# Where the float32 Strassen sums of the activations wait, and when their low parts are made, in a two-layer encoder trunk in split float32

## The chip, the cores and the metric

One core of one Trainium2 chip runs the whole program. The metric is device time in microseconds (us), from the start to the end of one launch; the kernel before takes 2497.34 us, the median of 3 runs (2496.92 to 2497.78).

## What is computed

Two requests (528 and 272 tokens of 1024 features, meta tokens included, 800 columns together) pass through a trunk of two layers with shared weights. Each layer is half a feed-forward block, a mixer, and half a feed-forward block again, so there are four feed-forward passes:

```python
def swiglu(x, w_gate, w_up, w_down):
    return (jax.nn.silu(x @ w_gate) * (x @ w_up)) @ w_down

for layer in range(DEPTH):
    h = h + 0.5 * swiglu(rms_norm(h, norm_ffn1[layer]), ...)
    hn = rms_norm(h, norm_mix[layer])
    h = h + (even_mixer(hn, ...) if layer % 2 == 0 else fourier_mixer(hn, ...))
    h = h + 0.5 * swiglu(rms_norm(h, norm_ffn2[layer]), ...)
return rms_norm(h, norm_final)[:, N_META:]
```

The width of the feed-forward block is 2816 = 22 tiles of 128. Everything is float32. The change touches only how the activations, silu(gate) * up, are prepared for the product with `w_down`.

## The kernel before

**Split products.** TensorE multiplies in the type fp32r. Each float32 operand is split: ScalarE writes a high part (`ACT.Copy` to fp32r), VectorE subtracts it from the float32 source and writes the low part, and TensorE adds three products, hi*hi, hi*lo and lo*hi. So every weight block and every activation form costs one ScalarE and one VectorE instruction, and needs its float32 source until the low part is there.

**Strassen's scheme.** A feed-forward pass (`f` = 0 to 3) works on 22 tiles `j`. Tiles 0 and 1 are made plainly. From tile 2 on, gate and up together are a 2x2 product in the Winograd form: seven products P1, P5, P6, P3, P7, P2, P4 (the order of `PRODUCTS`), each with one weight unit of 128x512 (`WEIGHT_OF`; A11, S1, S2, S4, S3, A12, A22, the S being sums that VectorE makes) and one form of the input (`FORM_OF`; B11, T1, T2, B22, T3, B21, N4). The input's two halves of tokens have `C` = `FFN_COLS[f]` columns each: 392 in pass 0, 400 in passes 1 and 2, 384 in pass 3. The tiles are grouped in `CHUNKS` = (4, 4, 4, 4, 6). After each of the first four chunks come two down groups (`g` = 0, 1; `down_group`): each is seven Strassen products again, of `w_down` blocks and of seven forms of the chunk's activations, and VectorE adds each product from PSUM to `h` (`down_adds`, L1464) before TensorE may reuse its bank. The last six tiles go down plainly.

**The forms of the activations.** A chunk has two pairs of tiles (k = 0, 1). The four quarters of a pair, B11 and B12 (from the even tile) and B21 and B22 (from the odd one), are products of `up` and `gate`; VectorE makes the sums T1 = B12 - B11, T3 = B12 - B22, T2 = B22 - T1, N4 = B21 - T2 (`act_sum`, L1429); ScalarE writes the high parts (`act_form_high`, L914), VectorE the low ones (`act_form_low`, L1439). The float32 forms `act32` and the low parts `act_lo` are the same memory: a low part takes the place of its own source. `ACT_AT` gives each form its place, for both. B22, T2 and T3 lie next to each other and are split by one instruction of 3x`C` columns, called "B22" in the code. B12 shares place 6 with N4.

**What sets the order.** Nothing is scheduled by a tool: each engine's program is written out in `ffn`, in steps between calls of `weights_to(n)`. On ScalarE such a call makes the high parts of all weight units up to n + 4, on VectorE the low parts up to n + 3 and the S sums up to n + 5. The engines meet at semaphores. TensorE (`down_group`) waits at each down product for the weight unit's low part (`w_ready`), in group 0 for the form's low parts of both pairs (`act_ready`), and for VectorE to have emptied the bank (`strassen_added`): P6 needs P1's add, P3 that of P5, P7 that of P6, P4 that of P7.

In the second pair of a chunk the quarters of the last tile come late. VectorE therefore makes the two halves of that tile's product apart (`product_half`): first B22, from which T3 and T2 follow, and later B21 and N4. In the kernel before, all of it but the low parts of B21 and N4 stands ahead of the first `down_adds` of group 0. The first pair's sums and low parts are made during the chunk's third tile (`odd` in the code, j % 4 == 2 within a chunk), the waits of which are in `ffn` of the `vector` block at L1634 to L1660.

## Time and profile before

| what | value |
|---|---|
| median of 3 runs | 2497.34 us (2496.92 to 2497.78) |
| the profiled execution | 2500.72 us |
| its span, first to last instruction | 2498.9 us |
| mean granted TensorE clock, share of full | 0.987 |
| TensorE matmul busy | 2404.6 us (96%) |
| VectorE busy | 1987.6 us (80%) |
| ScalarE busy | 1087.5 us (44%) |
| GpSimd busy | 80.0 us (3%) |
| DMA traffic | 169.68 MB, 68 GB/s |
| share of the chain that ended last | PE 76%, DVE 16%, issue 6%, ACT 1% |

PE is TensorE, PEld its weight loads, DVE VectorE, ACT ScalarE, POOL GpSimd, SP the engine that issues the DMAs. The profiled execution is one run; its own time stands 1.8 us above its span and 3.4 us above the median of the three timed runs. Busy shares are means over the whole program, so a stretch in which an engine is full can hide in them. Matmuls are pipelined, so one takes 0.34 us from start to end but the next starts 0.18 us after it.

### The profile page before, as it was taken

The page shows a single profiled execution, that of the slowest core. Times are in us where ns is not written, and L with a number is a line of the kernel's source. Part 1 is how long each engine was busy: PE and PEld are TensorE (multiplying, and loading weights), DVE is VectorE, ACT ScalarE, POOL GpSimd, SP SyncE. Part 2 cuts the span into 40 slices and gives each one's busy share as a digit, 9 for nine tenths or more (in the row PEclk, how much of TensorE's full clock was granted, in tenths as well). Part 3 has the DMA queues.
Part 4 walks back from the last instruction along what each step waited for, and adds up shares of the span by engine and source line. Part 5 has one row for each costly group of instructions (what it writes and reads, how often), then busy time and mean ns, then how long its engine had stood idle before and what let it go on. Part 6 is the DMA issues. An engine that isn't in the chain of part 4 may idle for free.

```text
span 2498.9 us, 36765 instructions
## 1 busy us (share of the span) xinstructions
PE 2404.6 (96%) x13364; PEld 2348.6 (94%) x13364; DVE 1987.6 (80%) x3664; ACT 1087.5 (44%) x2028; POOL 80.0 (3%) x86
## 2 busy tenths in 40 slices
PE   9999999999999999999999999999999999999998
...
DMA packets 92338, 169.68 MB, mean 68 GB/s; under 512 B 10624, under 2 KB 23296, under 8 KB 92032
## 3 DMA queue, kind: packets, MB, share of 16 engines
...
q14 instruction: 70, 0.57, 0.1%
...
## 4 chain that ended last, share of the span: by engine, by line
PE 76%; DVE 16%; issue 6%; ACT 1%; DMA 0%; POOL 0%; DVEq 0%; SPq 0%; POOLq 0%; ACTq 0%
PE banks L1904 13%; PE banks L1984 12%; PE banks L1985 12%; PE banks L1983 12%; PE banks L2056 6%; PE banks L2058 6%; PE banks L2057 6%; PE banks L2002 3%; PE banks L1897 3%; DVE w_lo L1215 3%; DVE act_lo L1439 2%; DVE act L1429 1%; DVE w_sum L1207 1%; DVE w_sum L1205 1%; PE banks L2185 1%
## 5 line engine op out<-in xcount | busy, mean ns | idle before, releaser
L1984 PE MATMUL banks<-xf_lo,w_hi 128*128 128x400 f32 (+2 forms) x2240 | 767.3, 343 | 0.0
L1983 PE MATMUL banks<-xf_hi,w_hi 128*128 128x400 f32 (+2 forms) x2240 | 764.7, 341 | 2.1 <-ACT p L1005 2.1
L1985 PE MATMUL banks<-xf_hi,w_lo 128*128 128x400 f32 (+2 forms) x2240 | 765.4, 342 | 0.0
L805 ACT ACTIVATE w_hi<-w_sum 128x512 fp32r<-128x512 f32 x464 | 288.1, 627 | 444.7 <-DVE w_sum L1199 170.6
L1983 PEld LDWEIGHTS banks<-xf_hi,w_hi 128*128 128x128 f32 x2240 | 420.4, 188 | 2.7 <-issue 2.7
L1985 PEld LDWEIGHTS banks<-xf_hi,w_lo 128*128 128x128 f32 x2240 | 422.5, 189 | 0.0
L1984 PEld LDWEIGHTS banks<-xf_lo,w_hi 128*128 128x128 f32 x2240 | 420.6, 188 | 0.0
L2056 PE MATMUL banks<-act_hi,w_hi 128*128 128x400 f32 (+2 forms) x896 | 315.3, 352 | 49.5 <-issue 33.2
L1215 DVE TENSOR_TENSOR w_lo<-raw,w_hi 128x512 fp32r<-128x512 f32 (+2 forms) x492 | 329.1, 676 | 17.2 <-ACT w_hi L805 17.0
L805 ACT ACTIVATE w_hi<-raw 128x512 fp32r<-128x512 f32 (+2 forms) x492 | 288.7, 599 | 111.6 <-PE banks L1904 72.4
L1215 DVE TENSOR_TENSOR w_lo<-w_sum,w_hi 128x512 fp32r<-128x512 f32 x464 | 319.0, 694 | 0.7 <-ACT w_hi L805 0.7
L2058 PE MATMUL banks<-act_hi,w_lo 128*128 128x400 f32 (+2 forms) x896 | 311.0, 347 | 0.0
L2057 PE MATMUL banks<-act_lo,w_hi 128*128 128x400 f32 (+2 forms) x896 | 310.8, 347 | 0.0
L1464 DVE SCALAR_TENSOR_TENSOR h<-banks,h 128x400 f32<-128x400 f32 (+4 forms) x624 | 249.3, 461 | 6.1 <-PE banks L2058 5.5
L2056 PEld LDWEIGHTS banks<-act_hi,w_hi 128*128 128x128 f32 x896 | 172.6, 193 | 62.9 <-issue 37.1
L2057 PEld LDWEIGHTS banks<-act_lo,w_hi 128*128 128x128 f32 x896 | 172.9, 193 | 0.1
L2058 PEld LDWEIGHTS banks<-act_hi,w_lo 128*128 128x128 f32 x896 | 172.6, 193 | 0.0
L1199 DVE TENSOR_TENSOR w_sum<-raw 128x512 f32<-128x512 f32 x112 | 77.4, 691 | 67.2 <-PE banks L1985 67.1
L914 ACT ACTIVATE act_hi<-act 128x400 fp32r<-128x400 f32 (+5 forms) x160 | 103.7, 658 | 49.7 <-DVE act L1429 37.1
L1439 DVE TENSOR_TENSOR act_lo<-act,act_hi 128x400 fp32r<-128x400 f32 (+5 forms) x160 | 115.3, 730 | 3.3
L997 ACT ACTIVATE g<-banks 128x400 f32<-128x400 f32 (+2 forms) x80 | 40.0, 500 | 162.5 <-PE banks L1985 162.5
L1019 ACT ACTIVATE up<-banks 128x400 f32<-128x400 f32 (+2 forms) x80 | 40.0, 500 | 160.2 <-PE banks L1985 160.2
...
## 6 DMA issues: line engine op xcount, KB each, us to landing
...
raw<-down_dram SPq DMA_DIRECT2D x128, 256.0 KB, 3.4
...
```

The costliest lines, as they stand in the source:

```text
L805: A.activation(w_hi[:, n % NS, 0:u.cols], source, ACT.Copy).then_inc(w_hi_done, 1)
L914: A.activation(act_hi[:, forms, k, 0:C], act32[:, forms, k, 0:C], ACT.Copy).then_inc(act_hi_done, 1)
L1215: V.tensor_tensor(w_lo[:, n % NS, 0:u.cols], source, as32(w_hi[:, n % NS, 0:u.cols]), ALU.subtract).then_inc(w_ready, 1)
L1439: V.tensor_tensor(act_lo[:, forms, k, 0:C], act32[:, forms, k, 0:C], as32(act_hi[:, forms, k, 0:C]), ALU.subtract).then_inc(act_ready, 1)
L1464: last = V.scalar_tensor_tensor(h[:, m, t:t + n], banks[:, bank, c0:c0 + n], 0.5, h[:, m, t:t + n], ALU.mult, ALU.add)
L1904: ins = M.matmul(banks[:, bank + half, 0:cols], a, b[:, half * cols:(half + 1) * cols], start=first and j == 0, stop=last and j == 2)
L1983: M.matmul(out, a_hi, b_hi, start=fresh and k == 0, stop=False, skip_group_check=True)
L1984: M.matmul(out, a_hi, b_lo, start=False, stop=False, skip_group_check=True)
L1985: ins = M.matmul(out, a_lo, b_hi, start=False, stop=k == KP - 1, skip_group_check=True)
L2056: M.matmul(out, a_hi, b_hi, start=fresh and k == 0, stop=False, skip_group_check=True)
L2057: M.matmul(out, a_hi, b_lo, start=False, stop=False, skip_group_check=True)
L2058: ins = M.matmul(out, a_lo, b_hi, start=False, stop=k == 1, skip_group_check=True)
```

## The change

The float32 forms get a table of places of their own, `ACT32_AT`: T1 now waits in place 5, T2 in place 6 (over B12, then under N4), while the high and low parts stay together in `ACT_AT`, T3 in place 4 and T2 in place 5. T2 is split by instructions of its own, and "B22" is B22 with T3 (2x`C` columns). The sum T2 waits for T3 now, N4 for both parts of T2. `n4`, a float32 form of the input, moves to places 0 to 3 of `act32`, and so the first product into them waits for `form_ready`. On VectorE the low part of a first pair's T1 is made a tile earlier, that of a second pair's T1 ahead of its B22; the low part of T2 follows its sum, and the up half, the B21 quarter, N4, and the low parts of B22 with T3, B21 and N4 are spread over the first down group.

```diff
@@ -110,13 +110,17 @@
 GROUPS = 2
-ACT_AT = {"B11": 0, "B21": 1, "T1": 2, "B22": 3, "T2": 4, "T3": 5, "N4": 6, "B12": 6}
+ACT_AT = {"B11": 0, "B21": 1, "T1": 2, "B22": 3, "T3": 4, "T2": 5, "N4": 6}
+ACT32_AT = {"B11": 0, "B21": 1, "B12": 6, "B22": 3, "T1": 5, "T3": 4, "T2": 6, "N4": 6}
...
-ACT_FORMS = ("B11", "T1", "B22", "B21", "N4")
+ACT_FORMS = ("B11", "T1", "T2", "B22", "B21", "N4")
 ACT_SUMS = ("T1", "T3", "T2", "N4")
...
+TAKEN_BY = {"B11": "T1", "T2": "T2", "B22": "T2", "B21": "N4"}
 N_PAIRS = CHUNK_AT[PLAIN_CHUNK] // 2
@@ -397,7 +401,7 @@
-    (_, n4) = scope([("before_n4", [P, WL + 2 * XF + AC + 4 * T], f32), ("n4", [P, KP, TH], f32)])
+    n4 = act32[:, 0:KP, 1, :]
     diag = plain_act_h32[:, 4, :]
@@ -905,13 +909,14 @@
             c = CHUNK_OF[j]
-            k, C, at = (j - CHUNK_AT[c]) // 2, FFN_COLS[f], ACT_AT[name]
+            k, C, at, source = (j - CHUNK_AT[c]) // 2, FFN_COLS[f], ACT_AT[name], ACT32_AT[name]
             if name in ("B11", "B21"):
...
             else:
-                act.wait_ge(act_summed, act_sum_at(f, c, k, "T2" if name == "B22" else name))
-            forms = slice(at, at + 3) if name == "B22" else slice(at, at + 1)
-            A.activation(act_hi[:, forms, k, 0:C], act32[:, forms, k, 0:C], ACT.Copy).then_inc(act_hi_done, 1)
+                act.wait_ge(act_summed, act_sum_at(f, c, k, "T3" if name == "B22" else name))
+            n = 2 if name == "B22" else 1
+            A.activation(act_hi[:, at:at + n, k, 0:C], act32[:, source:source + n, k, 0:C], ACT.Copy)\
+                .then_inc(act_hi_done, 1)
@@ -1024,6 +1029,7 @@
                     if t == 2 and split:
+                        act_form_high(J - 1, "T2")
                         act_form_high(J - 1, "B22")
@@ -1033,9 +1039,12 @@
                         if split:
+                            act_form_high(J, "T2")
                             act_form_high(J, "B22")
-                            weights_to(n0 + 7)
+                            for q in range(3):
+                                weights_to(DS[f][c][0] + q)
                             act_form_high(J, "B21")
+                            weights_to(DS[f][c][0] + 3)
                             act_form_high(J, "N4")
@@ -1399,7 +1408,9 @@
                 else:
-                    at = slice(ACT_AT["B21"], ACT_AT["B22"] + 1, 2) if t % 2 else slice(0, ACT_AT["B12"] + 1, 6)
+                    if j == LEAD:
+                        dve.wait_ge(form_ready, N_FORM * (f + 1))
+                    at = slice(ACT32_AT["B21"], ACT32_AT["B22"] + 1, 2) if t % 2 else slice(0, ACT32_AT["B12"] + 1, 6)
                     out, a, b = act32[:, at, t // 2, 0:C], two(up[:, 0:W]), two(gate[j % 2][:, 0:W])
@@ -1412,7 +1423,7 @@
                     dve.wait_ge(up1_done, J + 1)
-                V.tensor_tensor(act32[:, ACT_AT["B22" if half else "B21"], 1, 0:C], up[:, cols],
+                V.tensor_tensor(act32[:, ACT32_AT["B22" if half else "B21"], 1, 0:C], up[:, cols],
                                 gate[j % 2][:, cols], ALU.mult).then_inc(prod_half if half else prod_done, 1)
@@ -1424,20 +1435,24 @@
                     dve.wait_ge(act_summed, act_sum_at(f, c, k, b))
-                if name == "T3" and c == k == 0:
-                    dve.wait_ge(form_ready, N_FORM * (f + 1))
-                V.tensor_tensor(act32[:, ACT_AT[name], k, 0:C], act32[:, ACT_AT[a], k, 0:C],
-                                act32[:, ACT_AT[b], k, 0:C], ALU.subtract).then_inc(act_summed, 1)
+                if name == "T2":
+                    dve.wait_ge(act_summed, act_sum_at(f, c, k, "T3"))
+                if name == "N4":
+                    dve.wait_ge(act_hi_done, act_at(f, c, k, "T2"))
+                    dve.wait_ge(act_ready, act_at(f, c, k, "T2"))
+                V.tensor_tensor(act32[:, ACT32_AT[name], k, 0:C], act32[:, ACT32_AT[a], k, 0:C],
+                                act32[:, ACT32_AT[b], k, 0:C], ALU.subtract).then_inc(act_summed, 1)
...
                 dve.wait_ge(act_hi_done, act_at(f, c, k, name))
-                dve.wait_ge(act_summed, act_sum_at(f, c, k, {"B11": "T1", "T1": "T2"}.get(name, "N4")))
-                forms = slice(at, at + 3) if name == "B22" else slice(at, at + 1)
-                V.tensor_tensor(act_lo[:, forms, k, 0:C], act32[:, forms, k, 0:C], as32(act_hi[:, forms, k, 0:C]),
-                                ALU.subtract).then_inc(act_ready, 1)
+                if name in TAKEN_BY:
+                    dve.wait_ge(act_summed, act_sum_at(f, c, k, TAKEN_BY[name]))
+                n, source = 2 if name == "B22" else 1, ACT32_AT[name]
+                V.tensor_tensor(act_lo[:, at:at + n, k, 0:C], act32[:, source:source + n, k, 0:C],
+                                as32(act_hi[:, at:at + n, k, 0:C]), ALU.subtract).then_inc(act_ready, 1)
@@ -1616,6 +1631,7 @@
                     if j == LEAD:
+                        act_form_low(j - 2, "T1")
                         form_low(f, "N4" if f in EARLY else "T3")
@@ -1643,8 +1659,8 @@
                     if odd:
+                        act_form_low(j - 1, "T2")
                         act_sum(j - 1, J - 1, "N4")
-                        act_form_low(j - 1, "T1")
                     weights_to(n0 + 5)
@@ -1652,6 +1668,8 @@
                         V.tensor_tensor(g[:, 0:C], g[:, 0:C], r1, ALU.mult).then_inc(scaled, 1)
+                    if even:
+                        act_form_low(j - 1, "T1")
                     if odd:
@@ -1662,18 +1680,16 @@
                         act_sum(j, J, "T2")
-                        act_form_low(j, "T1")
-                        up_first(j, J)
-                        product_half(j, J, 0)
-                        act_sum(j, J, "N4")
-                        act_form_low(j, "B22")
+                        weights_to(n0 + 7)
+                        act_form_low(j, "T2")
                     elif last:
...
                 if split:
-                    last_tile = CHUNK_AT[c] + n_tiles - 1
+                    j = CHUNK_AT[c] + n_tiles - 1
+                    J = f * FF_TILES + j
                     for g in range(GROUPS):
@@ -1681,11 +1697,18 @@
                             if g == 0 and q == 2:
-                                act_form_low(last_tile, "B21")
-                            if g == 0 and q == 3:
-                                act_form_low(last_tile, "N4")
+                                act_form_low(j, "B22")
+                            elif g == 0 and q == 3:
+                                up_first(j, J)
+                                product_half(j, J, 0)
+                            elif g == 0 and q == 4:
+                                act_form_low(j, "B21")
+                            elif g == 0 and q == 5:
+                                act_form_low(j, "N4")
                             if g or q:
                                 weights_to(DS[f][c][g] + q)
+                            if g == 0 and q == 3:
+                                act_sum(j, J, "N4")
             limit = WF[0] if f == 2 else N_UNITS
@@ -2048,7 +2071,7 @@
                             if g == 0 and mu == 0:
-                                part = "B22" if form in ("T2", "T3") else form
+                                part = "B22" if form == "T3" else form
                                 pe.wait_ge(act_ready, act_at(f, c, k, part))
...
                             at = ACT_AT[form]
```

What stands where now. The first place is VectorE at the end of a chunk's last tile and in the first down group, in a pass with `C` = 400. Rows name the float32 sums and products `act32`, the low parts `act_lo`, the adds to the residual `h<-banks`, and the low parts of weights `w_lo`. Before, from the product B22 on:

```order
L1415 TENSOR_TENSOR act32<-up,g1 128x400 [waits up2_scaled,silu_half]
L1429 TENSOR_TENSOR act32<-act32 128x400 [waits prod_half]
L1429 TENSOR_TENSOR act32<-act32 128x400 [waits act_summed,prod_half]
L1439 TENSOR_TENSOR act_lo<-act32,act_hi 128x400 [waits act_summed,act_hi_done]
L1383 TENSOR_TENSOR up<-banks,rstd 128x400 [waits unit_done]
L1415 TENSOR_TENSOR act32<-up,g1 128x400 [waits up1_done,silu_done]
L1429 TENSOR_TENSOR act32<-act32 128x400 [waits act_summed,prod_done]
L1439 TENSOR_TENSOR act_lo<-act32,act_hi 128x3x400 [waits act_summed,act_hi_done]
L1464 SCALAR_TENSOR_TENSOR h<-banks,h 128x400 [waits down_part]
L1464 SCALAR_TENSOR_TENSOR h<-banks,h 128x400 [waits unit_done]
L1215 TENSOR_TENSOR w_lo<-w_sum,w_hi 128x512 [waits w_hi_done] x2
L1464 SCALAR_TENSOR_TENSOR h<-banks,h 128x400 [waits down_part]
```

and now, from the same point (here L1426 is `product_half`, L1443 `act_sum`, L1454 `act_form_low`, L1479 `down_adds`, L1224 `weight_lo`, L1392 the up half):

```order
L1426 TENSOR_TENSOR act32<-up,g1 128x400 [waits up2_scaled,silu_half]
L1443 TENSOR_TENSOR act32<-act32 128x400 [waits prod_half]
L1443 TENSOR_TENSOR act32<-act32 128x400 [waits act_summed,prod_half]
L1224 TENSOR_TENSOR w_lo<-w_sum,w_hi 128x512 [waits w_hi_done]
L1454 TENSOR_TENSOR act_lo<-act32,act_hi 128x400 [waits act_summed,act_hi_done]
L1479 SCALAR_TENSOR_TENSOR h<-banks,h 128x400 [waits down_part]
L1479 SCALAR_TENSOR_TENSOR h<-banks,h 128x400 [waits unit_done]
L1224 TENSOR_TENSOR w_lo<-w_sum,w_hi 128x512 [waits w_hi_done]
L1479 SCALAR_TENSOR_TENSOR h<-banks,h 128x400 [waits down_part]
L1479 SCALAR_TENSOR_TENSOR h<-banks,h 128x400 [waits unit_done]
L1454 TENSOR_TENSOR act_lo<-act32,act_hi 128x2x400 [waits act_summed,act_hi_done]
L1224 TENSOR_TENSOR w_lo<-raw,w_hi 128x512 [waits w_hi_done]
```

Between T2's sum and the first add to `h` stand one weight unit's low part and T2's, where five instructions stood. The low part of B22 with T3 follows the second add. From the third add on it reads now:

```order
L1479 SCALAR_TENSOR_TENSOR h<-banks,h 128x400 [waits down_part]
L1479 SCALAR_TENSOR_TENSOR h<-banks,h 128x400 [waits unit_done]
L1392 TENSOR_TENSOR up<-banks,rstd 128x400 [waits unit_done]
L1426 TENSOR_TENSOR act32<-up,g1 128x400 [waits up1_done,silu_done]
L1208 TENSOR_TENSOR w_sum<-raw 128x512 [waits raw_full2,raw_full0,unit_done]
L1224 TENSOR_TENSOR w_lo<-raw,w_hi 128x512 [waits w_hi_done]
L1443 TENSOR_TENSOR act32<-act32 128x400 [waits act_hi_done,act_ready,act_summed,prod_done]
L1479 SCALAR_TENSOR_TENSOR h<-banks,h 128x400 [waits strassen_added,down_part]
L1479 SCALAR_TENSOR_TENSOR h<-banks,h 128x400 [waits strassen_added,unit_done]
L1454 TENSOR_TENSOR act_lo<-act32,act_hi 128x400 [waits act_summed,act_hi_done]
L1211 TENSOR_TENSOR w_sum<-w_sum,raw 128x512 [waits sum_made,raw_full1,unit_done]
L1224 TENSOR_TENSOR w_lo<-raw,w_hi 128x512 [waits w_hi_done]
```

The up half, B21 and N4's sum stand behind the third add, where they stood ahead of the first; B21's low part stands behind the fourth add and N4's, a few rows further, behind the fifth, where they stood behind the second and the third.

The second place is VectorE in the chunk's third tile, where the first pair's sums are made, from the sum T3. Before:

```order
L1429 TENSOR_TENSOR act32<-act32 128x400 [waits prod_done]
L1429 TENSOR_TENSOR act32<-act32 128x400 [waits act_summed,prod_done]
L1202 TENSOR_TENSOR w_sum<-w_sum,raw 128x512 [waits sum_made,raw_full5,unit_done]
L1215 TENSOR_TENSOR w_lo<-raw,w_hi 128x512 [waits w_hi_done]
L1429 TENSOR_TENSOR act32<-act32 128x400 [waits act_summed,prod_done]
L1439 TENSOR_TENSOR act_lo<-act32,act_hi 128x400 [waits act_summed,act_hi_done]
L1205 TENSOR_TENSOR w_sum<-raw,w_sum 128x512 [waits sum_made,raw_full1,unit_done]
L1215 TENSOR_TENSOR w_lo<-w_sum,w_hi 128x512 [waits w_hi_done]
```

Now:

```order
L1443 TENSOR_TENSOR act32<-act32 128x400 [waits prod_done]
L1443 TENSOR_TENSOR act32<-act32 128x400 [waits act_summed,prod_done]
L1211 TENSOR_TENSOR w_sum<-w_sum,raw 128x512 [waits sum_made,raw_full5,unit_done]
L1224 TENSOR_TENSOR w_lo<-raw,w_hi 128x512 [waits w_hi_done]
L1454 TENSOR_TENSOR act_lo<-act32,act_hi 128x400 [waits act_summed,act_hi_done]
L1443 TENSOR_TENSOR act32<-act32 128x400 [waits act_hi_done,act_ready,act_summed,prod_done]
L1214 TENSOR_TENSOR w_sum<-raw,w_sum 128x512 [waits sum_made,raw_full1,unit_done]
L1224 TENSOR_TENSOR w_lo<-w_sum,w_hi 128x512 [waits w_hi_done]
```

T2's low part stands ahead of N4's sum, which waits for it (`act_ready`), and no low part of T1 stands there. The third place is ScalarE in the same tile, from the copy of `up` out of PSUM (L1019 before, L1024 now). Before:

```order
L1019 ACTIVATE up<-banks 128x400 [waits prod_done,unit_done]
L805 ACTIVATE w_hi<-w_sum 128x512 [waits unit_done,sum_made]
L914 ACTIVATE act_hi<-act32 128x3x400 [waits act_summed]
L914 ACTIVATE act_hi<-act32 128x400 [waits prod_done]
L805 ACTIVATE w_hi<-w_sum 128x512 [waits unit_done,sum_made]
L914 ACTIVATE act_hi<-act32 128x400 [waits act_summed]
```

Now:

```order
L1024 ACTIVATE up<-banks 128x400 [waits prod_done,unit_done]
L809 ACTIVATE w_hi<-w_sum 128x512 [waits unit_done,sum_made]
L918 ACTIVATE act_hi<-act32 128x400 [waits act_summed]
L918 ACTIVATE act_hi<-act32 128x2x400 [waits act_summed]
L918 ACTIVATE act_hi<-act32 128x400 [waits prod_done]
L809 ACTIVATE w_hi<-w_sum 128x512 [waits unit_done,sum_made]
```

T2's high part is an instruction of its own, behind the copy of `up` and one weight unit's high part.

## Rows read from the trace of the kernel before

**Rows 1.** The page, busy time of each engine over the whole span.
```profile
PE 2404.6 (96%) x13364; PEld 2348.6 (94%) x13364; DVE 1987.6 (80%) x3664; ACT 1087.5 (44%) x2028; POOL 80.0 (3%) x86
```

**Rows 2.** Waits of PE over the whole program: us in total, times, longest us.
```profile
PE banks L2056 <- issue: 33.2, 22, 2.0
PE banks L2056 <- DVE act_lo L1439: 16.1, 16, 1.6
```

**Rows 3.** Timeline of PE: start us, us, instruction [idle before <- releaser].
```profile
1139.61 0.45 PE L2056 MATMUL banks<-act_hi,w_hi 128*128 128x400 f32 x1 [0.78 <-DVE act_lo L1439]
...
1143.43 0.42 PE L2056 MATMUL banks<-act_hi,w_hi 128*128 128x400 f32 x1 [1.92 <-issue]
...
1152.47 0.42 PE L2056 MATMUL banks<-act_hi,w_hi 128*128 128x400 f32 x1 [0.21 <-issue]
```

**Rows 4.** Windows: us, busy us (instructions) of each engine, granted clock, DMA.
```profile
core 0: us, PE busy (x) PEld busy (x) DVE busy (x) ACT busy (x) POOL busy (x), PEclk, DMA share, GB/s
1114.20:1135.50 21.30, 21.30 (x119) 21.30 (x118) 21.15 (x36) 11.65 (x21) 0.00 (x0) 1.00 0.26 75
1135.93:1154.74 18.81, 15.90 (x86) 14.91 (x86) 18.43 (x34) 6.79 (x11) 0.00 (x0) 1.00 0.19 56
1039.56:1059.46 19.90, 17.20 (x85) 16.54 (x85) 19.52 (x36) 6.97 (x12) 0.00 (x0) 0.91 0.17 53
368.04:387.54 19.50, 15.90 (x85) 14.68 (x85) 19.12 (x45) 6.76 (x11) 0.00 (x0) 1.00 0.19 54
178.47:198.59 20.12, 17.04 (x86) 16.40 (x86) 19.74 (x47) 6.76 (x11) 0.00 (x0) 0.92 0.18 53
2308.07:2327.74 19.67, 16.66 (x86) 16.06 (x86) 19.29 (x43) 6.72 (x11) 0.00 (x0) 0.91 0.18 54
```

**Rows 5.** Timeline of DVE, end of a last tile and first down group, pass 1.
```profile
1137.21 0.57 DVE L1415 TENSOR_TENSOR act<-up,g 128x400 f32<-128x400 f32 x1
1137.82 1.06 DVE L1429 TENSOR_TENSOR act<-act 128x400 f32<-128x400 f32 x2
...
1140.14 0.58 DVE L1415 TENSOR_TENSOR act<-up,g 128x400 f32<-128x400 f32 x1
...
1141.44 1.41 DVE L1439 TENSOR_TENSOR act_lo<-act,act_hi 128x1200 fp32r<-128x1200 f32 x1
1142.76 1.05 DVE L1464 SCALAR_TENSOR_TENSOR h<-banks,h 128x400 f32<-128x400 f32 x2
...
1151.79 1.06 DVE L1464 SCALAR_TENSOR_TENSOR h<-banks,h 128x400 f32<-128x400 f32 x2
1152.75 0.70 DVE L1205 TENSOR_TENSOR w_sum<-raw,w_sum 128x512 f32<-128x512 f32 x1
```

**Rows 6.** Timeline of DVE, third tile of the same chunk.
```profile
1115.72 0.69 DVE L1202 TENSOR_TENSOR w_sum<-w_sum,raw 128x512 f32<-128x512 f32 x1
...
1116.92 0.57 DVE L1429 TENSOR_TENSOR act<-act 128x400 f32<-128x400 f32 x1
1117.41 0.57 DVE L1439 TENSOR_TENSOR act_lo<-act,act_hi 128x400 fp32r<-128x400 f32 x1
...
1119.10 0.57 DVE L1651 TENSOR_TENSOR g<-banks,g 128x400 f32<-128x400 f32 x1
```

**Rows 7.** Timeline of ACT, third and fourth tile of the same chunk.
```profile
1116.45 0.51 ACT L1019 ACTIVATE up<-banks 128x400 f32<-128x400 f32 x1 [2.83 <-PE banks L1985]
1116.85 0.62 ACT L805 ACTIVATE w_hi<-w_sum 128x512 fp32r<-128x512 f32 x1
...
1125.87 0.48 ACT L1005 ACTIVATE p<-banks 128x400 f32<-128x400 f32 x1
```

**Rows 8.** Timeline of DVE, a last tile and its down group in pass 0.
```profile
369.63 0.56 DVE L1415 TENSOR_TENSOR act<-up,g 128x392 f32<-128x392 f32 x1
...
375.10 1.20 DVE L1464 SCALAR_TENSOR_TENSOR h<-banks,h 128x392 f32<-128x392 f32 x4
...
384.59 0.64 DVE L1464 SCALAR_TENSOR_TENSOR h<-banks,h 128x136 f32<-128x136 f32 x2
```

## The prediction

> **What bounds the kernel now.** The page's busy times come first: TensorE is busy for 96% of the span and VectorE for 80% [rows 1], so time is won or lost only where TensorE waits. The table of PE's waits says where: L2056, the first product of a down block, waited 16.1 us for activations' low parts, 16 times, and 33.2 us for "issue", 22 times, up to 2.0 us each [rows 2]. Sixteen is the number of chunks with down groups (four in each pass). PE's timeline shows the pattern in one chunk of pass 1: P5 waits 0.78 us for T1's low part, P6 1.92 us, P4 0.21 us [rows 3]. The "issue" before P6 is VectorE too. The pack of three low parts starts at 1141.44, the first add to `h` at 1142.76 and its first half lasts to 1143.3 [rows 5]; P6 starts at 1143.43, because it needs that add to empty P1's bank. The windows give the size: this group 0 took 18.81 us at full clock, of which matmuls filled 15.90, and VectorE was busy for 18.43 [rows 4]. The 21.3 us before it, two tiles, are TensorE's without a gap and also VectorE's, 21.15 busy [rows 4]. So from the third tile of a chunk to the end of group 0 VectorE, full, carries a backlog, and a group 0 is as long as that backlog makes it.
>
> A second cost hangs on the waits. In another chunk of pass 1 the same group took 19.90 us with a mean granted clock of 0.91 [rows 4]: a piece of it ran at 1.2 instead of 2.4 GHz, after TensorE had idled ahead of P6. Nine of the sixteen groups have such a fall, the first and the last of them with clocks of 0.92 and 0.91 [rows 4]; seven are like the 18.81 one.
>
> **The change, part by part,** in the chunk of [rows 3, 5 to 7]. An independent 400-column instruction of VectorE takes its queue 0.49 us and is complete after 0.57; one that needs the result just made starts 0.61 after it (1137.21 to 1137.82); two weight instructions take 1.20 (1115.72 to 1116.92); the pack of three takes 1.32 (1141.44 to 1142.76) [rows 5, 6]. Semaphores between engines add about 0.05, and a product of 12 matmuls takes 2.18 (119 starts in 21.3 us [rows 4]).
>
> *Third tile.* VectorE is free for T2's low part at 1116.9 as before, or 0.13 later because T2 now waits for T3. But T2's high part stands on ScalarE behind the copy of `up`, which starts at 1116.45 when P7 ends, and a weight unit at 1116.85: it runs from 1117.37 [rows 7] to about 1117.90. So VectorE idles about 0.9 us, where before it went on with N4's sum at 1116.92. T2's low part is complete at 1118.5, N4's sum ends its turn at 1119.05, the weights at 1120.25, and the sum into `g` starts there instead of at 1119.10 [rows 6]: 1.15 late. The pack, now of two forms, gives back a third less a start, 0.42. VectorE leaves the tile 0.72 late. ScalarE's copy of p5 in the fourth tile, at 1125.87 [rows 7], becomes 0.72 late too and ends at 1127.1; P3 needs it at 1127.2. I price that at nothing; if it is late it costs 0.1 in passes 0 and 3, and hides in the waits that follow.
>
> *Fourth tile.* T1's low part moves ahead of the product B22, +0.48. That product starts at 1138.4 instead of 1137.21 [rows 5]. P5 no longer waits: T1's low part is there at 1137.3 and P5 is due at 1138.1. Won: 0.93.
>
> *Down to P6.* B22, T3 and T2 at 0.61 each, T2's high part 0.55 after the sum is complete, its low part 0.49: the first add starts at 1141.3 instead of 1142.76. P6 starts at 1141.97, 1.46 earlier, 1.67 late instead of 2.08 (the idle of 1.92 [rows 3] leaves out 0.16 that a matmul's modelled end covers).
>
> *Behind P6.* What was taken out ahead of the first add now stands between the adds. From 1141.3: add 0.97, weights 0.60, add 0.97, then B22's and T3's low parts, complete 0.98 later, at 1144.8; P3, due at 1144.2, waits 0.65. Then weights 0.60, add 0.97, the up half 0.61 and B21 0.49, weights 1.20, N4's sum 0.49, add 0.97, and B21's low part complete at 1150.7. P2 is due at 1149.25 and waits 1.4. Weights 1.20, the fifth add 0.97 and N4's low part 0.57 end at 1153.4; P4 waits another 0.4 and ends at 1155.6. Group 0 takes 19.7 us instead of 18.81. The fifth add itself starts at 1151.8, as it did (1151.79 [rows 5]); what is late is that N4's low part stands behind it where P4 needed only that add. The waits are not removed, they are dealt out, and the last of them is longer.
>
> *Other chunks.* In passes 0 and 3 adds are cut in three or four pieces, 1.08 to 1.20 us. In pass 0 the first add came 5.47 after B22 (369.63 to 375.10) and the fifth at 384.59 [rows 8]; by the same steps the first comes at about 373.7, the fifth again near 384.6, and N4's low part behind it makes P4 1.0 late: 20.5 us instead of 19.50 [rows 4]. Pass 3 I take like pass 0. In first chunks of passes 0 and 3 the third tile is fuller, and T2's high part waits for one more weight: +0.25 each.
>
> *The falls.* With waits of 0.65, 1.4 and 0.4 behind P6, a fall there costs little more, as VectorE ends the group anyway. So where a fall was, the group goes from 19.9 to 19.7 in passes 1 and 2 (five groups, -0.25 each) and from 20.12 or 19.67 [rows 4] to 20.5 or 20.1 in passes 0 and 3 (four groups, +0.4).
>
> *Sum.* 3 x 0.9 + 4 x 1.0 + 0.5 - 5 x 0.25 + 4 x 0.4 = +7.5 us. One T2 split more per pair on each engine, 32 in all, is in it (0.07 each of VectorE's time). DMAs, weights' order and TensorE's instructions stay. Against the profiled execution's 2500.7 that is 2508; its median stands 3.4 lower, so I expect 2505.
>
> Bounds. The least lateness of the third tile is none (ScalarE's part early enough, T1's low part gone ahead): 0.72 less in all sixteen, -11.5. The most is that the falls stay as they are and cost in full, nine times 1.1: +10.
>
> **Rivals.** *A: the spread hides* (faster). If the low parts of B22, B21 and N4 fell into spare time of VectorE, P6's gain of 1.46 would last: 16 x 1.46 = 23 us, 2474. For it speaks that VectorE is busy for only 80% of the whole. The Trainium skill's "Perfetto Trace Analysis" (Optimizing Scalar/DVE Operations) says of an engine that is not saturated but causes gaps on others that cutting its instructions up may get the work done sooner; by that rule A is what happens. Against it stand the 18.43 of 18.81 [rows 4]. It decides at P2: A holds if B21's low part is complete before 1149.2, and I find it 1.4 us after.
>
> *B: the third tile costs nothing* (no change or a little faster): the lower bound above, 7.5 - 11.5 = -4, 2493. It needs T2's high part complete by 1117.0, and the copy ahead of it starts only at 1116.45.
>
> *C: new falls* (slower still). Each chunk has two waits of 1.4 to 2.1 us now, at P6 and at P2. A fall after P2 has only P4's 0.4 us to hide in and costs about the 1.1 that it does in [rows 4]: in ten of sixteen, +11, 2516. The longest wait shrinks from 2.1 to 1.7 in passes 1 and 2, which speaks against more falls. The Trainium skill's "TensorE: Matmul & The Clock Gate" (A second HAM failure mode: psum-queue depth-cycling) tells of a kernel in which frequent short idling alone made the clock go to and fro; by that C is likelier, and no row here shows it, as every fall in a group 0 follows the longest wait.
>
> **How the numbers follow.** My case 0.60; C 0.12; B 0.13; A 0.10; other 0.05. The likeliest time is 2505. What a measurement can tell from no change is 0.2%, 5 us. My own case, with 0.15 us of error in each chunk, spans 2501 to 2509 and leaves about one in six of it under 2502.3. The range 2492 to 2515 leaves out A, part of C and little else. Faster 0.16, same 0.22, slower 0.62.
>
> **What would show it.** In the profile after: P5's wait on T1's low part gone; P6's wait about 1.7 in passes 1 and 2; new waits ahead of P3, P2 and P4 near 0.6, 1.4 and 0.4, by low parts; groups 0 of 19.6 to 19.8 us at full clock; an idle of 0.9 us on VectorE in each third tile, ended by ScalarE's high part. I am wrong if P2 does not wait, if that idle is missing, or if the number of falls moves far from nine.

## The result, and the profile after

The changed kernel takes 2503.03 us (median of 10 runs, 2501.34 to 2504.93), the kernel before 2496.97 (median of 10, 2494.80 to 2499.74). The ratio is 1.0025, with a 95% interval of 1.0015 to 1.0034: slower by a quarter of a per cent. The profiled execution took 2503.1 us (span 2501.3, clock 0.992), so it stands at its median, where that of before stood 3.75 above its own (2500.72).

The page of after, engine rows; the waits of PE over the whole program (us in total, times, longest); and windows of pass 1, a fourth tile, its group 0 and its group 1, with a group 0 of pass 0 as the last row:

```profile
PE 2404.4 (96%) x13364; PEld 2333.7 (93%) x13364; DVE 1989.1 (80%) x3696; ACT 1088.6 (44%) x2060; POOL 80.7 (3%) x86
```
```profile
PE banks L2079 <- issue: 25.5, 16, 1.7
PE banks L2079 <- DVE act_lo L1454: 24.4, 28, 1.5
...
PE banks L2006 <- ACT p L1010: 2.7, 3, 1.3
...
PE banks L2006 <- ACT g L1002: 1.2, 2, 0.6
```
```profile
core 0: us, PE busy (x) PEld busy (x) DVE busy (x) ACT busy (x) POOL busy (x), PEclk, DMA share, GB/s
...
1123.13:1138.66 15.53, 15.53 (x85) 15.25 (x85) 15.46 (x27) 8.39 (x16) 0.00 (x0) 1.00 0.23 69
1138.66:1157.82 19.16, 16.29 (x86) 14.92 (x85) 18.85 (x36) 6.79 (x12) 0.00 (x0) 1.00 0.18 56
1157.82:1173.04 15.22, 15.22 (x86) 15.22 (x86) 15.22 (x29) 4.96 (x8) 0.00 (x0) 1.00 0.24 70
369.57:389.35 19.78, 16.19 (x86) 14.68 (x85) 19.47 (x47) 6.74 (x12) 0.00 (x0) 1.00 0.17 53
```

L2079 is the old L2056 [rows 2]. "Issue" is down from 33.2 us (P6 sixteen times and P4 six times) to 25.5 (P6 alone), the waits for low parts are up from 16.1 to 24.4: the sum is nearly the same. Group 0 takes 19.16 us at full clock where it took 18.81, and 19.78 where it took 19.50 [rows 4], and VectorE is as full as it was (18.85 of 19.16). The whole difference lies in the fourth tile and group 0 of the sixteen chunks: their lengths, from first start to first start, differ by +2.4 us together, and so do the two spans (2501.3 and 2498.9).

PE's timeline in this group (the chunk of [rows 3, 5 to 7], 2.51 us later by the start of its fourth tile):

```profile
1142.87 0.35 PE L2081 MATMUL banks<-act_hi,w_lo 128*128 128x400 f32 x1
1144.67 0.42 PE L2079 MATMUL banks<-act_hi,w_hi 128*128 128x400 f32 x1 [1.46 <-issue]
...
1147.32 0.35 PE L2081 MATMUL banks<-act_hi,w_lo 128*128 128x400 f32 x1
1147.58 0.45 PE L2079 MATMUL banks<-act_hi,w_hi 128*128 128x400 f32 x1
...
1151.83 0.34 PE L2081 MATMUL banks<-act_hi,w_lo 128*128 128x400 f32 x1
1153.44 0.45 PE L2079 MATMUL banks<-act_hi,w_hi 128*128 128x400 f32 x1 [1.27 <-DVE act_lo L1454]
...
1155.18 0.42 PE L2079 MATMUL banks<-act_hi,w_hi 128*128 128x400 f32 x1
...
1155.61 0.34 PE L2081 MATMUL banks<-act_hi,w_lo 128*128 128x400 f32 x1
1156.09 0.45 PE L2079 MATMUL banks<-act_hi,w_hi 128*128 128x400 f32 x1
```

Where nothing waits, a matmul starts 0.18 us after the one before; what is above that is the wait. P6 waits 1.62 (1142.87 to 1144.67). The other three waits stand ahead of a product's fourth matmul, not its first: 0.08 in P3, 1.43 in P2, 0.30 in P4, whose first three matmuls (1155.18 to 1155.61) ran before it. P5 waits for nothing.

### The profile page after: what moved, and what is told of

Same layout as the page of the kernel before. It is cut to its first block, busy times and chain, and to the rows that moved or that the text cites. A ratio compares the mean times of both kernels' runs of the same rounds, so it can differ in the third digit from the quotient of the medians.

```text
span 2501.3 us, 36829 instructions
## 1 busy us (share of the span) xinstructions
PE 2404.4 (96%) x13364; PEld 2333.7 (93%) x13364; DVE 1989.1 (80%) x3696; ACT 1088.6 (44%) x2060; POOL 80.7 (3%) x86
## 4 chain that ended last, share of the span: by engine, by line
PE 66%; DVE 24%; issue 6%; ACT 2%; DMA 0%; DVEq 0%; POOL 0%; SPq 0%; POOLq 0%; ACTq 0%
PE banks L1927 13%; PE banks L2007 12%; PE banks L2008 12%; PE banks L2006 12%; DVE w_lo L1224 5%; PE banks L2079 4%; PE banks L2081 4%; PE banks L2080 4%; DVE act_lo L1454 3%; PE banks L1920 3%; PE banks L2025 3%; DVE h L1479 3%; DVE act L1443 2%; DVE w_sum L1211 1%; DVE w_sum L1216 1%
## 5 line engine op out<-in xcount | busy, mean ns | idle before, releaser
L2006 PEld LDWEIGHTS banks<-xf_hi,w_hi 128*128 128x128 f32 x2240 | 420.2, 188 | 10.1 <-issue 8.1
L2079 PE MATMUL banks<-act_hi,w_hi 128*128 128x400 f32 (+2 forms) x896 | 312.8, 349 | 51.3 <-issue 25.5
L1224 DVE TENSOR_TENSOR w_lo<-raw,w_hi 128x512 fp32r<-128x512 f32 (+2 forms) x492 | 326.9, 671 | 15.7 <-ACT w_hi L809 15.3
L1224 DVE TENSOR_TENSOR w_lo<-w_sum,w_hi 128x512 fp32r<-128x512 f32 x464 | 318.6, 690 | 0.9 <-ACT w_hi L809 0.9
L2081 PE MATMUL banks<-act_hi,w_lo 128*128 128x400 f32 (+2 forms) x896 | 305.4, 341 | 0.0
L2080 PE MATMUL banks<-act_lo,w_hi 128*128 128x400 f32 (+2 forms) x896 | 305.1, 341 | 0.0
L1479 DVE SCALAR_TENSOR_TENSOR h<-banks,h 128x400 f32<-128x400 f32 (+4 forms) x624 | 246.0, 450 | 0.0
L2079 PEld LDWEIGHTS banks<-act_hi,w_hi 128*128 128x128 f32 x896 | 168.1, 188 | 74.4 <-DVE act_lo L1454 41.1
L918 ACT ACTIVATE act_hi<-act 128x400 fp32r<-128x400 f32 (+2 forms) x192 | 106.7, 580 | 148.1 <-DVE act L1426 73.4
L1454 DVE TENSOR_TENSOR act_lo<-act,act_hi 128x400 fp32r<-128x400 f32 (+2 forms) x192 | 119.8, 631 | 10.4 <-ACT act_hi L918 10.3
L1024 ACT ACTIVATE up<-banks 128x400 f32<-128x400 f32 (+2 forms) x80 | 40.0, 500 | 151.9 <-PE banks L2008 151.9
L1002 ACT ACTIVATE g<-banks 128x400 f32<-128x400 f32 (+2 forms) x80 | 39.9, 499 | 145.4 <-PE banks L2008 145.4
```

Of the source, the lines that this page charges most:

```text
L918: A.activation(act_hi[:, at:at + n, k, 0:C], act32[:, source:source + n, k, 0:C], ACT.Copy)\
L1224: V.tensor_tensor(w_lo[:, n % NS, 0:u.cols], source, as32(w_hi[:, n % NS, 0:u.cols]), ALU.subtract).then_inc(w_ready, 1)
L1454: V.tensor_tensor(act_lo[:, at:at + n, k, 0:C], act32[:, source:source + n, k, 0:C], as32(act_hi[:, at:at + n, k, 0:C]), ALU.subtract).the ...
L1479: last = V.scalar_tensor_tensor(h[:, m, t:t + n], banks[:, bank, c0:c0 + n], 0.5, h[:, m, t:t + n], ALU.mult, ALU.add)
L2006: M.matmul(out, a_hi, b_hi, start=fresh and k == 0, stop=False, skip_group_check=True)
L2079: M.matmul(out, a_hi, b_hi, start=fresh and k == 0, stop=False, skip_group_check=True)
```

## What the engines did in the chunk

VectorE of after in the same chunk, third tile first:

```profile
1120.44 0.57 DVE L1454 TENSOR_TENSOR act_lo<-act,act_hi 128x400 fp32r<-128x400 f32 x1 [0.70 <-ACT act_hi L918]
...
1122.85 0.57 DVE L1667 TENSOR_TENSOR g<-banks,g 128x400 f32<-128x400 f32 x1
...
1141.02 0.57 DVE L1426 TENSOR_TENSOR act<-up,g 128x400 f32<-128x400 f32 x1
...
1144.01 1.05 DVE L1479 SCALAR_TENSOR_TENSOR h<-banks,h 128x400 f32<-128x400 f32 x2
...
1152.82 0.57 DVE L1454 TENSOR_TENSOR act_lo<-act,act_hi 128x400 fp32r<-128x400 f32 x1
...
1154.50 1.05 DVE L1479 SCALAR_TENSOR_TENSOR h<-banks,h 128x400 f32<-128x400 f32 x2
1155.47 0.57 DVE L1454 TENSOR_TENSOR act_lo<-act,act_hi 128x400 fp32r<-128x400 f32 x1
```

The idle for T2's high part is there, 0.70. The sum into `g` starts 1.24 us later than in [rows 6] (1122.85 - 2.51 - 1119.10), the product B22 1.30 later (1141.02 - 2.51 - 1137.21). Then, measured from P1's start, the first add comes at 5.35 instead of 6.83, and the fifth at 15.84 instead of 15.86 [rows 5]: P6 is reached sooner, and the end of the add queue not at all. What is new is N4's low part behind it.

## The experiments

Twelve kernels ran, each 4 to 11 times. Times are medians; the ratio is to runs of before beside them, whose medians were 2497.54 to 2498.76. The changed kernel was timed beside a before of 2496.97, so where a time is set against its 2503.03, up to 1.8 us of the difference can be that; sums of stretches from the profiles stand beside such differences. "Theory Q" below is that group 0 ends when VectorE's queue, full since the third tile, is through. Falls of the clock are counted in the profiled execution of each.

**The kernel before, again.**

> The kernel before, unchanged, for a second profile. Where TensorE idles 2.1 us ahead of P6 the first profile had nine groups 0 with a fall of the clock; the changed kernel has none. Theory F (the number of falls varies from execution to execution, and the profiled one of before had more than the median run): about four falls of 1.1 us here if this execution lies near the median of 2497, nine if it lies near 2501; its time minus 1.1 us per fall comes out near 2491 either way. Rival (falls are fixed by the order of work): the same nine groups again, and the same time, 2500 to 2501.

2497.68 us, ratio 0.9997 (0.9988 to 1.0005). The profiled execution, 2495.55 us (span 2493.8), has three falls instead of nine. The same group as a fallen and an unfallen one, in two chunks of pass 1:

```profile
944.34:964.37 20.03, 17.34 (x86) 16.66 (x86) 19.65 (x36) 7.13 (x12) 0.00 (x0) 0.91 0.19 53
1135.98:1154.77 18.79, 15.89 (x86) 14.90 (x86) 18.41 (x34) 6.80 (x11) 0.00 (x0) 1.00 0.19 56
```

Six falls fewer, and the sixteen groups 0 are 6.0 us shorter together: 1.0 each (1.0 to 1.3 in passes 1 and 2, 0.6 in passes 0 and 3). The span is only 5.1 us shorter, since this execution was 0.8 us longer elsewhere. So the number is no property of the order: theory F holds. By this price the median run of before has about five (3.75 / 1.0 below nine), an estimate, since other stretches vary by almost 1 us too.

**T2's low part and N4's sum behind the weights in the third tile.**

```diff
+                    weights_to(n0 + 5)
                     if odd:
                         act_form_low(j - 1, "T2")
                         act_sum(j - 1, J - 1, "N4")
-                    weights_to(n0 + 5)
```

> The changed kernel, with one move: in each third tile T2's low part and N4's sum come behind the two weight instructions that followed them. Theory Q (a group 0 ends when VectorE's full queue, backed up since the third tile, is through): the idle of 0.70 us of VectorE, ended by T2's high part, goes, since the weights fill it, and each of the 16 chunks ends about 0.7 us earlier: -11 us, 2492. Rival W (the waits inside group 0 come from its own order, and each tile before it is TensorE's): the idle is harmless, since VectorE catches up in the fourth tile; 0 to -2 us, 2501 to 2503.

2492.51 us, ratio 0.9976 (0.9966 to 0.9985): -10.5 against the changed kernel; in the profiles the fourth tiles and groups 0 are 11.9 us shorter together. The same chunk, fourth tile and group 0:

```profile
1118.11:1133.42 15.31, 15.31 (x86) 15.31 (x85) 15.21 (x27) 8.19 (x15) 0.00 (x0) 1.00 0.24 70
1133.42:1152.02 18.60, 16.31 (x86) 14.93 (x86) 18.32 (x35) 6.79 (x12) 0.00 (x0) 1.00 0.19 57
```

The fourth tile is back at 15.31 and group 0 is 0.56 shorter, 0.78 together for an idle of 0.70. An idle two tiles ahead of the wait counted in full: theory Q holds, W falls. This order alone is faster than both kernels.

**Low parts ahead of the adds.**

```diff
+                            if g == 0 and q == 4:
+                                act_form_low(j, "B21")
+                            elif g == 0 and q == 5:
+                                act_form_low(j, "N4")
                             if q:
                                 down_adds(c, g, q - 1)
...
-                            elif g == 0 and q == 4:
-                                act_form_low(j, "B21")
-                            elif g == 0 and q == 5:
-                                act_form_low(j, "N4")
```

> The changed kernel, with the low part of B21 ahead of the fourth add to h and that of N4 ahead of the fifth, where they stood behind them. Same work in another order. Theory Q: P2 starts 1.0 us earlier, P4 then waits 1.0 us longer, since it needs both N4's low part and the fifth add; group 0 as long as before, 19.2 us at 400 columns, total 2503 within 2. Rival W (each wait stands for itself): P2's wait shrinks by 1.0 in sixteen chunks and nothing takes its place, -16 us, 2487.

2508.06 us, ratio 1.0035 (1.0021 to 1.0049). The gain of W is not there, but 5 us are lost (3.8 in the groups of the profiles), outside my "within 2". PE's timeline, P2 and P4:

```profile
1154.16 0.45 PE L2079 MATMUL banks<-act_hi,w_hi 128*128 128x400 f32 x1 [0.49 <-DVE act_lo L1454]
...
1157.34 0.42 PE L2079 MATMUL banks<-act_hi,w_hi 128*128 128x400 f32 x1 [1.28 <-issue]
```

P2's wait did go over to P4, but at P4 it is now the add, which holds back all of the product, where the low part of the second pair held back all but three matmuls. That is 0.2 to 0.3 us in each group.

**VectorE's weights one step later in group 0.**

```diff
+                            lag = 1 if g == 0 and 3 <= q < 6 else 0
                             if g or q:
-                                weights_to(DS[f][c][g] + q)
+                                weights_to(DS[f][c][g] + q - lag)
```

> The changed kernel, with VectorE's weight step of the fourth, fifth and sixth product of group 0 each one place later, so that one step (a sum and a low part, 1.2 us) falls behind N4's low part instead of ahead of it, and two come in the seventh. The weights are made three units ahead, so TensorE still has them in time. Theory Q: P2's wait falls from 1.6 to 0.4 us and P4 starts 1.2 us earlier; VectorE makes the step up in group 1, where it has idle time: 16 x -1.2 = -19 us, 2484. Rival D (the lead of the weights is needed: ScalarE or the loads fall behind): the wait goes over to the first products of group 1, w_lo as its releaser, 0 to +5 us.

2499.71 us, ratio 1.0005 (0.9996 to 1.0014), -3.3 against the changed kernel, where I expected -19. Group 0 and group 1 of the same chunk, and the product in group 1 that waits:

```profile
1135.85:1153.93 18.08, 16.32 (x85) 14.92 (x85) 17.74 (x34) 6.15 (x11) 0.00 (x0) 1.00 0.20 58
1153.93:1169.81 15.88, 15.40 (x85) 15.10 (x85) 15.88 (x30) 5.14 (x9) 0.00 (x0) 1.00 0.22 68
```
```profile
1158.92 0.42 PE L2080 MATMUL banks<-act_hi,w_hi 128*128 128x400 f32 x1 [0.47 <-DVE h L1479]
```

Group 0 became 1.1 us shorter, as Q has it, and group 1 0.7 longer (1.2 in pass 0), in all sixteen chunks 17.5 won and 13.5 lost: VectorE is full there too, and the steps made up stood ahead of the add for which group 1's P6 waits (not for a weight, as rival D had it). My "where it has idle time" was wrong: that idle begins only in the next chunk's first tile.

**The lag through group 1** (with the third tile's move).

```diff
-                                weights_to(DS[f][c][g] + q)
+                                weights_to(DS[f][c][g] + q - (1 if g or q >= 3 else 0))
```

> The changed kernel with T2's low part and N4's sum behind the weights in the third tile, and VectorE's weight steps one later from the fourth product of group 0 through all of group 1, caught up in the next chunk's first tile, where VectorE idles 6.5 us of 15.3. In the run that made them up already in group 0's last step, group 0 was 1.1 us shorter, but P6 of group 1 waited 0.9 us for the first add, which stood behind the two steps. Theory Q: group 0 1.1 us shorter in all sixteen chunks, group 1 as long as before, so 2492.5 - 17.6 = 2475. Rival D (the shorter lead of the weights costs something elsewhere): group 1 or the next chunk's first tile becomes longer by some of the 1.1, w_lo as the releaser; 2480 to 2492.

2479.74 us, ratio 0.9921 (0.9907 to 0.9934). Group 0 is 1.1 us shorter again, 17.54:

```profile
1128.22:1145.76 17.54, 16.35 (x85) 14.94 (x85) 17.23 (x33) 6.16 (x11) 0.00 (x0) 1.00 0.21 59
1145.76:1161.02 15.26, 15.26 (x85) 15.15 (x85) 15.26 (x29) 4.73 (x8) 0.00 (x0) 1.00 0.24 71
```

The gain is 12.8 of the 17.6 us expected: the groups 0 gave 17.1, and 3.9 went in the groups 1, most of it in passes 0 and 3, where adds are longer and a group 1 still grew by 0.55 and 0.28.

**The same lag in the kernel before**, as in the last diff and nothing else.

> The kernel before, and nothing changed but that its weight steps on VectorE come one later from the fourth product of group 0 through group 1. There P6's wait is caused by what stands ahead of the first add, no weights of a down group among it, and P4 waits only 0.3 us (0.7 in passes 0 and 3). Theory Q: only P4's wait goes, 8 x 0.3 + 8 x 0.7 = -8 us at most, 2490, and the falls stay as many as before. So the new order of the low parts is worth more (2475 beside 2490) once VectorE is relieved. Rival V (any relief of VectorE in group 0 counts in full in both orders): -17.6 us, 2481.

2496.18 us, ratio 0.9983 (0.9974 to 0.9992): 2.6 us between the medians, 2 to 6.5 by the interval, less than the 8 expected. Its unfallen groups are 0.43 (passes 1, 2) to 0.8 us shorter, about what Q had (0.3 and 0.7), the nine fallen ones of the profiled execution not, which hides most of it. V falls. Without falls the same gains in all sixteen groups would be about 9 us, an estimate from the unfallen ones. So a good part of the distance to the 13 us that the lag is worth in the new order is not the order itself but that the new order has no falls.

**The first add ahead of T2's low part, and sums later.**

```diff
                         act_sum(j, J, "T2")
-                        weights_to(n0 + 7)
-                        act_form_low(j, "T2")
...
+                            if g == 0 and q == 1:
+                                act_form_low(j, "T2")
-                            if g == 0 and q == 2:
+                            elif g == 0 and q == 2:
                                 act_form_low(j, "B22")
...
-                                weights_to(DS[f][c][g] + q)
+                                weights_to(DS[f][c][g] + q - 1, sums=SUM_AHEAD - (1 if g or q >= 4 else 0))
```

> As the run with the lag through group 1, and three moves more: the weight step of the chunk's end also one later, the first add to h ahead of T2's low part (in the 0.6 us in which ScalarE makes its high part), and the weight sums one unit later from the fifth product on. Theory Q: P6 starts up to 0.7 us earlier and P4, which waits for VectorE's whole queue, gains the sum (0.6 us) that is no longer ahead of it: 0.4 to 0.7 us in each chunk, 2464 to 2469. Rival R (TensorE's own chain from P6 on is the bound once VectorE is relieved, and only P6's gain counts): 0 to 0.3 us, 2470 to 2475.

2466.41 us, ratio 0.9869 (0.9855 to 0.9882): the fastest version, 1.3% below the kernel before. It makes three moves more than the last order, which were not taken apart. P6 waits for nothing in seven of the eight chunks of passes 1 and 2. Group 0 and group 1, and the one wait over 0.3 us that is left in this group, P2's:

```profile
1124.08:1140.94 16.86, 16.12 (x85) 15.11 (x85) 16.59 (x32) 5.64 (x10) 0.00 (x0) 1.00 0.21 62
1140.94:1156.17 15.23, 15.23 (x85) 15.23 (x85) 15.12 (x29) 4.72 (x8) 0.00 (x0) 1.00 0.24 71
```
```profile
1137.01 0.45 PE L2079 MATMUL banks<-act_hi,w_hi 128*128 128x400 f32 x1 [0.62 <-DVE act_lo L1454]
```

**P6 held by a weight.**

```diff
-                        weights_to(n0 + 7)
+                        weights_to(n0 + 8)
                         act_form_low(j, "T2")
```

> The changed kernel with one more weight low part (0.6 us) ahead of T2's low part and the first add, taken from behind it. P6 waits 2.3 us instead of 1.67; VectorE's work up to P4 is the same. Theory Q: P2's wait shrinks from 1.6 to 1.0, group 0 stays at 19.2 us at full clock, 2503; and as an idle over 2 us is back, falls of the clock return ahead of P3, of which P2's wait hides most: 2503 to 2506. Rival W (P6's wait counts by itself): 16 x 0.6 = +10 us, 2513. Rival N (falls have nothing to do with the length of the idle ahead of P6): no group 0 has a fall, as in the changed kernel.

2531.81 us, ratio 1.0131 (1.0117 to 1.0145), outside all three. The edit did more than I meant: that weight's high part stands on ScalarE behind T2's and B22's, and VectorE idles for it; P6 waits 3.5 us instead of 2.3.

```profile
1154.49 0.69 DVE L1224 TENSOR_TENSOR w_lo<-w_sum,w_hi 128x512 fp32r<-128x512 f32 x1 [1.28 <-ACT w_hi L809]
```
```profile
1148.35:1169.98 21.63, 18.28 (x86) 17.63 (x86) 19.00 (x36) 6.79 (x12) 0.00 (x0) 0.84 0.17 49
```

Fifteen groups of sixteen have a fall, and the group is up to 2.5 us longer. N falls. The one group without a fall (pass 3) takes 20.64 us, 1.25 longer than in the changed kernel, though P6 waits 1.85 longer there: that is VectorE's idle of 1.2, not P6's wait. One group is little to judge Q and W by; the next run asks the same almost without the idle.

**B22's and T3's low part ahead of the first add.**

```diff
                         act_form_low(j, "T2")
+                        act_form_low(j, "B22")
...
-                            if g == 0 and q == 2:
-                                act_form_low(j, "B22")
-                            elif g == 0 and q == 3:
+                            if g == 0 and q == 3:
```

> The changed kernel with the low parts of B22 and T3 (0.9 us) ahead of the first add instead of behind the second. P6 waits 0.9 to 1.1 us longer, 2.6 us; VectorE's work up to P4 is the same, and ScalarE has the high parts ready at most 0.2 us after VectorE wants them (the run that held P6 with a weight did not have that: VectorE idled 1.3 us for ScalarE). Theory Q: at full clock P2 and P4 wait less by what P6 waits more, group 0 19.2 to 19.4 us; falls of the clock come back in most groups, partly hidden; 2503 + 0 to 8. Rival W (P6's wait counts by itself): +16 us, 2519. Rival N (no falls): clock 0.993 as in the changed kernel.

2517.03 us, ratio 1.0078 (1.0065 to 1.0091). An unfallen and a fallen group of pass 1:

```profile
1048.32:1067.75 19.43, 16.04 (x85) 14.92 (x85) 18.94 (x36) 6.78 (x12) 0.00 (x0) 1.00 0.19 54
951.26:971.65 20.39, 17.57 (x85) 16.47 (x85) 19.06 (x36) 6.78 (x12) 0.00 (x0) 0.92 0.18 52
```

Without a fall the group is 0.27 longer than in the changed kernel (0.24 to 0.28 in all six such groups), 0.2 of it VectorE's idle for ScalarE, though P6 waits 1.2 longer: P6's wait by itself is not on the path. But ten groups have a fall, 0.8 us each beyond that (the group-0 lengths differ by 12.6 in all, 16 x 0.27 of it not from falls), more than the 8 us I allowed for.

**A wait for both pairs.**

```diff
-                                pe.wait_ge(act_ready, act_at(f, c, k, part))
+                                pe.wait_ge(act_ready, act_at(f, c, 1, part))
```

> The changed kernel, but TensorE waits for the low parts of both pairs before the first matmul of a product of group 0, where it waited for the first pair's and, after three matmuls (0.54 us), for the second pair's. My prediction's steps reckoned as if every wait were of this kind. Theory K (the three matmuls run under the wait are what I left out): P4 starts 0.5 us later, each group 0 is 0.5 us longer at most (19.2 to 19.7 at 400 columns), since VectorE's queue does not move: +5 to +8 us, 2508 to 2511. Rival (the wait sits at the add that empties the bank, which is unchanged): 0 to +2 us, 2503 to 2505.

2513.28 us, ratio 1.0063 (1.0050 to 1.0076): +10.3 against the changed kernel, a little over K's upper end.

```profile
1141.96:1161.73 19.77, 16.13 (x86) 14.93 (x86) 19.46 (x37) 6.79 (x12) 0.00 (x0) 1.00 0.18 54
```

19.77 us is what I had predicted for the changed kernel's group 0 (19.7), and the waits are too: 0.77 ahead of P3, 1.47 ahead of P2, 0.43 ahead of P4, all at the first matmul.

**P3's add behind N4's low part, with the weights two steps later, and with one.**

```diff
-                            if q:
+                            if q and (g, q) != (0, 4):
                                 down_adds(c, g, q - 1)
...
                             elif g == 0 and q == 5:
                                 act_form_low(j, "N4")
+                                down_adds(c, 0, 3)
```

and a count of `strassen_added` that follows the new order of the two adds; the first of the two has `- (2 if g or q == 6 else 1)` for `- 1` in the weights' step.

> As the run with the first add ahead of T2's low part (2466), with P3's add to h, which only group 1's P5 needs, put behind N4's low part, so that B21's low part comes 1.0 us earlier, and weight steps two later from the seventh product on. What is left in group 0 there is P2's wait of 0.9 us and P3's of 0.3. Theory Q: P2's wait goes, P4's does not come back; group 0 16.0 us instead of 16.85: 16 x -0.8 = -13, 2454. Rival G (VectorE is full in group 1 too, and what group 0 gains group 1 loses, its P6 waiting for the first add): -2 to -6, 2460 to 2464.

> As the run with P3's add behind N4's low part (2491), but with the weight steps one later only, as in the 2466 version. It tells apart why group 1 lost 1.0 us and the next chunk's first tile 0.7 there. Theory D (weights two later come too late, w_lo was the releaser): group 0 keeps its 0.5 us and the losses go, 2466 - 8 = 2458. Theory G (VectorE is full to the end of group 1's first products, so what group 0 gains group 1 loses at its P6): 2464 to 2467, with the first add to h as releaser of group 1's P6.

2491.43 us, ratio 0.9977 (0.9968 to 0.9987), and 2470.11 us, ratio 0.9885 (0.9868 to 0.9901); neither beats 2466, and both lie outside all that I had expected of them, the second by 3 us. Groups 0 and 1, two steps and then one, with the wait in group 1 of each:

```profile
1135.03:1151.38 16.35, 16.06 (x86) 14.84 (x85) 15.97 (x31) 5.63 (x10) 0.00 (x0) 1.00 0.23 65
1151.38:1167.70 16.32, 15.66 (x85) 15.28 (x86) 14.82 (x28) 4.10 (x8) 0.00 (x0) 1.00 0.22 60
```
```profile
1154.51 0.45 PE L2082 MATMUL banks<-act_hi,w_hi 128*128 128x400 f32 x1 [0.66 <-DVE w_lo L1226]
```
```profile
1124.38:1140.72 16.34, 16.16 (x86) 14.97 (x85) 15.96 (x31) 5.62 (x10) 0.00 (x0) 1.00 0.21 65
1140.72:1156.57 15.85, 15.59 (x85) 15.17 (x85) 15.80 (x30) 4.74 (x9) 0.00 (x0) 1.00 0.23 68
```
```profile
1145.63 0.42 PE L2082 MATMUL banks<-act_hi,w_hi 128*128 128x400 f32 x1 [0.27 <-DVE h L1481]
```

P2's wait went in both (passes 1 and 2; 0.2 to 0.5 of it is left in passes 0 and 3), and group 0 gained 0.5. With two steps, weights come too late (group 1 +1.1, the next chunk's first tile +0.8). With one, group 1 loses 0.6 at its P6, for the add, as G has it, and a little more than group 0 gained. This fits that the stretch in which VectorE is full, third tile to group 1, now bounds the chunk, so that order inside it no longer helps; two runs do not prove it for every order.

## Why the prediction came out as it did

2505 was predicted and 2503.03 measured; "slower by over 0.2%" was the likeliest case and came. That the number is so near is luck in part: two errors, 5.1 us too much in the sum over the chunks and 3.4 too much taken off for the median, largely cancelled.

| step | predicted | measured |
|---|---|---|
| idle for T2's high part | 0.9 | 0.70 |
| sum into `g`, later by | 1.15 | 1.24 |
| B22's product, later by | 1.20 | 1.30 |
| first add, earlier by | 1.46 | 1.48 |
| P5, P6 wait | 0, 1.67 | 0, 1.62 |
| P3, P2, P4 wait | 0.65, 1.4, 0.4 | 0.08, 1.43, 0.30 |
| fourth tile, longer by | 0 to 0.1 | 0.21; 0.37 in passes 0 and 3; 1.08 in their first chunks |
| group 0 at full clock, passes 1 and 2 | 19.7 | 19.2 |
| groups 0 with a fall | about nine | none |
| sum over the chunks | +7.5 | +2.4 |
| step from the profiled execution to the median | -3.4 | 0 |

**Right: the mechanism.** The waits were dealt out and not removed, the fifth add stayed where it was, and N4's low part behind it makes the end later. The runs show the reason that was given: an idle taken out two tiles ahead of group 0 came back in full, and P6's own wait 1.2 us longer cost 0.3.

**Wrong in size: "the fifth add 0.97 and N4's low part 0.57 end at 1153.4; P4 waits another 0.4 and ends at 1155.6. Group 0 takes 19.7 us".** I let P4 start when that low part is complete. TensorE waits for it only ahead of the second pair; three matmuls (0.54 us) run before. P4 started at 1155.18 and resumed at 1156.09, 17.43 us after P1's start, where the prediction has the low part's end (17.47). So VectorE's side was right, and the 0.5 us are the three matmuls. With the wait for both pairs the group takes 19.77, my sum: this is shown. P3's wait was over-estimated for the same reason. P2's 1.4 came out by two errors that cancelled: the three matmuls ran there too, but P2 was due 0.5 us sooner (12.81 us after P1's start, not 13.3), since P3 had hardly waited. The row of before could have told it: P5's wait ends at 1139.61 [rows 3], with P5 due at 1138.1, and what waited 0.93 there was P5's fourth matmul.

**Wrong: "I price that at nothing".** ScalarE's copy of p5 comes 0.83 us later in the fourth tile (1129.21 below; 0.72 expected), and that was 0.2 too late for the tile.

```profile
1129.21 0.48 ACT L1010 ACTIVATE p<-banks 128x400 f32<-128x400 f32 x1
```
```profile
PE banks L1983 <- ACT p L1005: 2.1, 2, 1.0
```

My "hides in the waits that follow" failed too, since VectorE's queue is what follows. In first chunks of passes 0 and 3 the fourth tile is 1.1 us longer. There TensorE waited for p5 in the kernel before already, 1.05 us (second line, of before), and waits 1.29 now; the larger part is a new wait of 0.6 for ScalarE's copy of `g` (L1002 in the table of the result). With the idle of the third tile gone the fourth tile is back at 15.31; in those first chunks it stays 0.5 longer.

**Wrong: the falls.** I kept nine, at little cost each, and took over the 3.4 us between the profiled execution and the median. The changed kernel has no fall in a group 0, and its profiled execution is its median. Class by class, fourth tile and group 0 together: the seven unfallen chunks cost 4.6 instead of 7.0 us, the nine fallen ones -2.2 instead of +0.6. The 3.75 us by which before's profiled execution exceeded its median are most likely the same falls: its second profile has six fewer, and over 61 executions of it timed beside the experiments the time goes up as the mean clock goes down (from 2492.9 us at 0.991 to 2502.8 us at 0.985), where the changed kernel's ten lie within 3.6 us and show no such trend. Without any fall before, the change would cost 10.5 us, an estimate from the unfallen chunks (8 x 0.60, 6 x 0.64, 2 x 0.93); the fastest of those 61 is 10.1 below the changed kernel. What the change gains against a median run, 4.4 us of that, is some four or five falls.

**Sums that do not come out as written.** 119 starts in 21.3 us give 2.15 us for 12 matmuls, since two of the 119 began before the window; the 2.18 that the prediction goes on with is what the tiles show (15.31 us for 84). And 0.15 us of error in each of sixteen chunks is 2.4 us, not the 4 of "2501 to 2509". Neither changes the forecast.

**The rivals.** A, the spread hides: P2 waits, as reckoned. The rule that I weighed with it, in the Trainium skill's "Perfetto Trace Analysis" (Optimizing Scalar/DVE Operations), speaks of an engine that isn't saturated. The trace does not speak against that rule, since its condition is not met: the 80% of the profile's page is a mean, and in this stretch the engine is 98% busy (18.85 of 19.16). So it was wrong to say that by this rule A is what happens. B, the third tile costs nothing: the idle is there. Taken out, it gave 2492.5, B's 2493. C, new falls after P2: none, though P6 and P2 both wait 1.4 us or more. The Trainium skill's "TensorE: Matmul & The Clock Gate" (A second HAM failure mode: psum-queue depth-cycling), whose case of frequent short idling would have made C likelier, is not borne out here: the clock is 0.992 with 44 waits of the down products and was 0.987 with 38, the longest of them longer. That section gives no length for its idling, so this does not contradict it either.
